# The last sixteen weight loads in halves of 64 partitions, each issued behind the load two ahead

**Trace summary.** One profiled execution on the slowest core, in us unless ns is written; L12 is line 12 of the kernel. 1 busy time (PEld: TensorE's weight loads), 2 busy tenths in 40 slices (PEclk: granted clock), 3 DMA queues, 4 the chain that ended last, 5 costly groups with the idle time before them and its releaser, 6 DMA issues.

```text
span 286.9 us, 3714 instructions; the slowest of 8 cores (283.5 to 286.9 us)
## 1 busy us (share of the span) xinstructions
PE 246.7 (86%) x1486; PEld 150.9 (53%) x1486; DVE 172.9 (60%) x337; ACT 82.5 (29%) x160; POOL 1.7 (1%) x10
## 2 busy tenths in 40 slices
PE   4328887889999999999999999999899998565776
PEld 1216666668788877888647853634433332111224
DVE  2986999992999999999967995610321201000104
ACT  2532733267515643400421207650110000000000
POOL 1000000000000000000000000000000000000000
PEclk9999999999997999999999999999999999999999
DMA  6999999999999999999999999999999999999961
GB/s 177 301 311 326 333 347 351 339 337 329 348 347 334 352 343 340 344 342 335 331 342 343 340 340 328 352 339 337 344 347 323 347 338 340 346 342 337 331 219 56
DMA packets 14851, 92.92 MB, mean 324 GB/s; under 512 B 1649, under 2 KB 2289, under 8 KB 4594
## 3 DMA queue, kind: packets, MB, share of 16 engines
q1 hardware_dynamic: 14546, 92.56, 95.4%
q10 hardware_dynamic: 288, 0.13, 0.2%
HBM read 92.42 MB, written 0.26 MB: 323 GB/s over the span
## 4 chain that ended last, share of the span: by engine, by line
PE 52%; DMA 28%; DVE 12%; ACT 4%; SPq 2%; issue 1%; DVEq 0%
PE bank L768 50%; DMA ring<-in_units 28%; DVE ring L510 6%; DVE xT L565 2%; DVE h_lo L573 2%; ACT h_hi L351 2%; SPq L297 1%; PE bank L1033 1%; PE bank L930 1%; SPq L280 1%; ACT L359 0%; ACT L357 0%; DVE w_split L550 0%; DVE y L763 0%; ACT w_split L340 0%
## 5 line engine op out<-in xcount | busy, mean ns | idle before, releaser
L510 DVE CUSTOM_DVE_ANT_0 ring<-ring,c_act,col 128x1024 f32<-128x1024 f32 x48 | 59.3, 1277 | 2.1 <-DMA ring<-in_units 2.1
L768 PE MATMUL bank<-h_hi,w_split 128*128 128x512 f32 x144 | 50.3, 419 | 10.4 <-DVE h_lo L573 10.4
L768 PE MATMUL bank<-w_split,h_hi 128*128 128x512 f32 x128 | 40.3, 396 | 0.0
L768 PE MATMUL bank<-ring,uT 128*64 128x512 f32 (+1 forms) x176 | 30.5, 483 | 8.9 <-DMA ring<-in_units 8.7
L768 PEld LDWEIGHTS bank<-h_hi,w_split 128*128 128x128 f32 x144 | 28.7, 199 | 17.3 <-issue 8.1
L768 PE MATMUL bank<-ring,h 128*64 128x512 f32 x128 | 29.2, 597 | 6.1 <-DMA ring<-in_units 5.1
L742 DVE TENSOR_TENSOR u_in<-bank,col 128x512 f32<-128x512 f32 x4 | 2.8, 692 | 52.4 <-PE bank L1088 52.4
L768 PE MATMUL bank<-h_lo,w_split 128*128 128x512 f32 x72 | 29.4, 408 | 0.0
L768 PEld LDWEIGHTS bank<-w_split,h_hi 128*128 128x128 f32 x128 | 24.0, 188 | 5.8 <-issue 0.7
L768 PE MATMUL bank<-ring,h_own 128*64 128x512 f32 (+2 forms) x160 | 26.2, 454 | 0.0
L768 PEld LDWEIGHTS bank<-ring,uT 128*64 128x64 f32 x176 | 10.8, 136 | 27.0 <-issue 15.9
(11 more groups left out here) (221 smaller groups left out, 279.2 us busy)
## 6 DMA issues: line engine op xcount, KB each, us to landing
ring<-in_units SPq DMA_DIRECT2D x80, 1024.0 KB, 21.6
ring<-in_units SPq DMA_DIRECT2D x4, 836.0 KB, 20.0
ring<-in_units SPq DMA_DIRECT2D x9, 256.0 KB, 20.6
xT<-in_xt SPq DMA_DIRECT2D x4, 512.0 KB, 7.3
ring<-in_units SPq DMA_DIRECT2D x1, 512.0 KB, 14.3
out<-y SPq DMA_DIRECT2D x2, 64.0 KB, 1.6
out<-y ACTq DMA_DIRECT2D x2, 64.0 KB, 1.6
col<-in_cols SPq DMA_DIRECT2D x1, 120.0 KB, 5.1
```

Source lines behind the costliest of these rows:

```text
L510: v.tensor_tensor_reduce(out=w, in0=w, in1=c_act[:], scale=1.0, scalar=col[:, V_BADA + f:V_BADA + f + 1], op0=ALU.mult, op1=ALU.add, accum ...
L768: return nc.tensor.matmul(out_, lhsT, rhs, start=start, stop=stop, skip_group_check=True)
```

**Old kernel.**

- time, median of 3 runs: 288.39 us (287.22 to 289.07)
- time of the profiled execution: 288.76 us
- its span, slowest core (all: 283.5 to 286.9): 286.9 us
- TensorE matmul busy: 246.7 us (86%)
- VectorE busy: 172.9 us (60%)
- DMA moved: 92.92 MB, mean 324 GB/s

**Computes.**

```python
merged = sigmoid(gate_a) * (out_a @ w_proj_a) + sigmoid(gate_b) * (out_b @ w_proj_b)
x = x + gate1 * (merged @ w_out)
h2 = rms_norm(x, norm2_g) * (1.0 + scale2) + shift2
y = square(relu(h2 @ w_mlp1 + b_mlp1)) @ w_mlp2 + b_mlp2
x = x + gate2 * y
```

**Patch.** Each of the last sixteen loads waits, besides its buffer, for the load two places ahead. The first fourteen of them are cut into partitions 0 to 63 and 64 to 127, and a half is issued when the same half of the load two ahead has landed; if that load wasn't cut, both halves wait for the whole of it. The lower halves have two semaphores of their own, used in turn. The pieces of the last two loads stay as they are, and the first two of each wait for the upper half, the other two for the lower half of the load two ahead. TensorE waits for both halves of a unit.

```diff
+HALVED = 16
...
+        lower_loaded = [sem(f"lower_loaded{i}") for i in range(2)]
...
+        def lower_landed(s):
+
+            n = s - len(ORDER) + HALVED
+            return lower_loaded[n % 2], 16 * (n // 2 + 1)
...
+                def behind_half(h):
+
+                    if h and s - 2 >= len(ORDER) - HALVED:
+                        sp.wait_ge(*lower_landed(s - 2))
+                    else:
+                        sp.wait_ge(loaded[SLOT[s - 2]], 16 * LOAD[s - 2])
+
...
                 if s >= len(ORDER) - 2:
 
                     for i in range(4):
+                        if i % 2 == 0:
+                            behind_half(i // 2)
                         w = slice(i * UNIT // 4, (i + 1) * UNIT // 4)
                         sp.dma_start(ring[SLOT[s]][:, w], packed(units[s], w)).then_inc(last_loaded[i + 4 * (n - N_PE + 2)], 16)
+                    continue
+                if s >= len(ORDER) - HALVED:
+                    behind_half(0)
+                    sp.dma_start(ring[SLOT[s]][0:P // 2, :], units[s][0:P // 2, :]).then_inc(loaded[SLOT[s]], 16)
+                    behind_half(1)
+                    sp.dma_start(ring[SLOT[s]][P // 2:P, :], units[s][P // 2:P, :]).then_inc(lower_landed(s)[0], 16)
                     continue
...
                 pe.wait_ge(*there)
+                if AT["pe", n] >= len(ORDER) - HALVED:
+                    pe.wait_ge(*lower_landed(AT["pe", n]))
```

**Predicted.** The prediction took the kernel to be bound by its loads where the change acts: 4 us gained by a more even drain, less about 0.5 us of bubbles, nets 3.5 us, 288.4 - 3.5 = 284.9 us, range 281.5 to 290.

**Effect.** Change in run time: +8.8%.

The changed kernel takes 314.92 us (median of 5 runs, 312.69 to 325.21) against 288.39 us before: ratio 1.088, 95% interval 1.085 to 1.092. Some executions of every kernel, the one before too, last some per cent longer than the rest with a lower granted clock on one die; the ratios and the times of the experiments leave them out, and where a kernel has no others it is set beside such an execution of the kernel before. The profiled execution has a span of 313.6 us on its slowest core (305.4 to 313.6), 26.7 us more than before.

The account below looks back on a forecast made before the run.

Parts of the forecast that it names:

- the loads bound the kernel in its tail: From 250 to 270 us all 16 DMA engines are busy, TensorE under two thirds; one load spans 247.58 to 278.31 us.
- The rate of the loads: At 334 to 346 GB/s a load takes about 3.0 us, three halves 4.5 us; no bytes are removed.
- pacing evens out the end: In the last sixteen loads, lagging DMA engines catch up; last piece lands near 280 us, span near 283, gaining 4 us.
- half a microsecond of bubbles: Cost set against the gain: 4.5 us of transfer stay queued, against roughly 2 us from issue to landing.
- two loads in flight keep the engines busy: Over the last sixteen loads, three halves stay queued at the next issue, so bubbles cost only about half a microsecond.
- The way to the other side named beforehand: Lag moves between engines; two loads in flight empty them 0.3 us per load: 292 us; slower by over 1% had 0.20.
- Behind the last landing: After the last piece lands: matmuls about 0.5 us, VectorE 0.58 us, store about 1.8 us.

**Why the prediction was wrong.**

The forecast was 284.9 us, from 281.5 to 290; it became 314.92 us, 8.8% slower than the 288.39 us of the kernel before. Point by point:

**That the loads bound the kernel in its tail: right.** On the slowest core TensorE waits for loads again and again from 240 us to the end, before and after, so every microsecond of DMA time counts. (In the kernel before, two of the eight cores had a granted clock of 0.81 there and TensorE busy for 29.2 and 29.5 of the 30 us from 242 to 272; they were not the slowest.) This is also why the miss is so large: nothing hid it.

**The rate of the loads: this is the step that failed, and the main cause.** The forecast noted that no bytes are removed and kept the time of a load: a whole one at 3.0 us, and three halves at 4.5 us, so 1.5 us each. That cutting a load by partitions could change its rate stood at nothing in the sum. In fact paced halves landed in turn, one every 2.4 us. With every transfer going into partitions 0 to 63 or 64 to 127, the slowest core loaded at 216 to 221 GB/s instead of 333 to 343, so a load took 4.8 us. Fourteen loads of 1.049 MB are 14.7 MB: 67 us at 218 GB/s, 43 us at 340, 24 us more by this estimate. The measured difference is 26.5 us. That the halves of partitions are the cause was shown by exchanging one thing at a time. Without any wait for a landing the halves still cost 8.9%. With all the waits, but even and odd partitions in place of upper and lower, the loss is 0.7% and the rate 318 to 334 GB/s on the eight cores. Halves in SBUF filled from even and odd rows of HBM run at 218 to 222 GB/s, even and odd partitions filled from halves of HBM at 303 to 331: it is the place that is written.

The Trainium skill bears on this. Its page "SBUF — State Buffer", section "Door 1: The DMA port swizzle (why `[64,N]` ≈ `[32,N]`)", says that partitions 0 to 63 reach only the 8 even ones of SBUF's 16 ports, and 64 to 127 the 8 odd ones, and gives about 218 GB/s as what these can take; the measured 216 to 221 GB/s on the slowest core (217 to 227 on all) agree. The same page says under "Can I just issue two DMAs to hit both halves?" that two such transfers serialize, since both go through the same 16 engines; with the paced halves this agrees. Halves queued without waits ran at 230 to 317 GB/s by core, above the 218 GB/s of one half, so there it holds in part only, and the measurement decides. By its rule for which partitions share a port, even and odd partitions each touch all 16, and the 318 to 334 GB/s of that cut agree.

**That pacing evens out the end: right, but its price at the start was left out.** The forecast counted the idle time of the DMA engines at the end, 3.1 us of it between 270 and 280 us, as something to win, and put half a microsecond of bubbles against a gain of 4 us. But the queue has to run down to the load two ahead before the first paced load can be issued. In the kernel that keeps all the waits and cuts loads into even and odd partitions, the engines of one core stand idle for 51% of the time from 225 to 235 us, 5.1 us (3.0 to 5.1 us on cores 0 to 5), and for 6% from 275 to 285 us, 0.6 us. What was won at the end was lost at the start: that kernel is 0.7% slower than the one before, where the forecast had 1.2% faster. With whole loads behind the same wait the loss is 1.9%.

**That two loads in flight keep the engines busy: nearly right for even and odd halves,** at 318 to 334 GB/s from 242 to 272 us against 332 to 345 before. Whole loads, two in flight, ran at 289 to 312 GB/s, and halves cut by columns at 273 to 330; why these lose more was not measured.

**The way to the other side named beforehand** was a drift that moves between engines, with empty engines at each load and 292 us. That is not what slowed the changed kernel: behind the pause at its start the engines were busy throughout (a share of 1.01 to 1.02 from 242 to 272 us), at a lower rate. Some of it shows with whole loads behind the same wait, where the share was 0.93 to 0.97 and the kernel 1.9% slower.

**Behind the last landing** the forecast kept the speed of TensorE. Its last 72 matmuls took 7.12 us instead of 5.84 at a lower granted clock, 0.88 in the last 14 us against 1.00. That is 1.3 of the 26.7 us between the spans; the last unit ahead of the two in pieces landed 25.1 us later.

**What to carry to other kernels.**

Two halves of one tile are not interchangeable when they are halves of the partitions: here, transfers into 64 neighbouring partitions, with two loads in flight, ran at 64% of the rate (218 of 340 GB/s), one landing behind the other, while alternate partitions kept 318 to 334 GB/s and a cut by columns 273 to 330. Without the limit on loads in flight the halves cost as much time, 8.9%. If a transfer must be cut, check which partitions each part writes before counting bytes. And a limit on loads in flight that begins in mid-stream pays for emptying the queue at its start, so its gain at the end has to be set against that.

**What the runs showed of the hardware that was not expected.**

- The busy share of the DMA engines doesn't show whether they run at the full rate: it was 1.01 at 216 GB/s and 1.01 at 333 GB/s. Only the bytes moved show the loss.
- Halves of partitions without any wait for a landing ran at 230 GB/s on one core and at 317 on another in the same execution, while paced halves gave 217 to 227 on all eight. The spread is measured; its reason isn't.
- TensorE was granted a mean clock of 0.64 to 0.83 in the slow stretch (242 to 272 us) on all cores of the changed kernel, a mixture of its two levels (1.00 is 2.4 GHz, 0.5 is 1.2 GHz), where the kernel before had 1.00 on six of them. On the slowest core this cost nothing there, for its chain of waits from 236 to 303 us is made of loads alone; the last matmuls, 1.3 us longer, were on the path.
